# Moving the corner operand's remainder of the seven-product blocks from GpSimd to VectorE

## The diff under test

GpSimd's loop over the corner remainders is gone. VectorE makes the same remainder in `corner_low(q)`, after the remainder of operand 1 of the next block (or `last_low(h, 1)` in a group's last block) and before `rest(q - 1)`. SyncE, ScalarE and TensorE wait for the same counts as before.

```diff
--- before.py
+++ after.py
@@ -793,11 +793,6 @@
                 output(PAIRS - 2)
                 for n in range(S_UP + 3, S_FFN):
                     remainder(SLABS * l + n)
-                for q in range(OPENS[l], FASTQ if l else OPENS[1]):
-                    s = pair_slot(q, 3)
-                    pool.wait_ge(op_hi[3], q + 1)
-                    pool.tensor_tensor(wl[:, s, 0:QT], fast_stage(pair_slab(q) + 1)[:, QT:2 * QT],
-                                       wh[:, s, 0:QT].bitcast(F32), ALU.subtract).then_inc(op_lo[3], 1)
                 if l + 1 < DEPTH:
                     for n in range(S_HEAD, S_HALF + AHEAD):
                         remainder(SLABS * l + n)
@@ -1727,6 +1722,12 @@
                 dve.wait_ge(op_hi[i], q + 1)
                 tt(wl[:, s, :], source, wh[:, s, :].bitcast(F32), SUB).then_inc(op_lo[i], 1)
 
+            def corner_low(q):
+                s = pair_slot(q, 3)
+                dve.wait_ge(op_hi[3], q + 1)
+                tt(wl[:, s, 0:QT], fast_stage(pair_slab(q) + 1)[:, QT:2 * QT], wh[:, s, 0:QT].bitcast(F32), SUB)\
+                    .then_inc(op_lo[3], 1)
+
             def down_low(h, m):
                 s, w = fast_slot(m), 2 * PARTS[h][1] * P
                 dve.wait_ge(wh_ready, plain(h, m) + 1 - RAW)
@@ -1841,6 +1842,7 @@
                         low(1, q + 1)
                     else:
                         last_low(h, 1)
+                    corner_low(q)
                     if q == OPENS[l]:
                         dve.wait_ge(rms_ready, 3 * l + 2)
                         dve.reciprocal(rscol[:], rscol[:]).then_inc(rs_ready, 1)
```

## What the kernel has to compute

```python
D_MODEL, SEQ, DEPTH = 1024, 512, 2
D_FF = ((8 * D_MODEL + 3 * 256 - 1) // (3 * 256)) * 256

def _swiglu(x, w_gate, w_up, w_down):
    return (jax.nn.silu(x @ w_gate) * (x @ w_up)) @ w_down
...
        x = x + (gate_a * branch_a + gate_b * branch_b) @ w_o[l]
        x = x + _swiglu(_rmsnorm(x, norm2_g[l]), w_ffn_gate[l], w_ffn_up[l], w_ffn_down[l])
```

## Where the time went without the edit

| | |
|---|---|
| time, median of 3 runs | 1524.07 us (1523.89 to 1525.61) |
| profiled execution: time, span | 1527.51 us, 1525.7 us |
| granted TensorE clock, mean | 0.992 of full speed |
| PE busy | 1484.4 us (97%) |
| DVE busy | 1161.0 us (76%) |
| ACT busy | 707.4 us (46%) |
| POOL busy | 368.5 us (24%) |
| GpSimd's corner remainders (L799) | 32, 28.3 + 27.2 us |
| VectorE's operand remainders from sums (L1728) | 64, 78.1 us |

### Its profile

One profiled execution on the slowest core, in us unless ns is written; L12 is line 12 of the kernel. 1 busy time (PEld: TensorE's weight loads), 2 busy tenths in 40 slices (PEclk: granted clock), 3 DMA queues, 4 the chain that ended last, 5 costly groups with the idle time before them and its releaser, 6 DMA issues.

```text
span 1525.7 us, 24125 instructions
## 1 busy us (share of the span) xinstructions
PE 1484.4 (97%) x9324; PEld 1236.9 (81%) x9324; DVE 1161.0 (76%) x1610; ACT 707.4 (46%) x1219; POOL 368.5 (24%) x220
## 2 busy tenths in 40 slices
PE   8999999999999999999999999999999999999998
PEld 3555887778799887778888888887787998998997
DVE  5998888678899689886662872586788995896794
ACT  5463168743565621333232413587435652453361
POOL 0000053454211440000344423444542120110010
PEclk9999999999999999999999999999999999999999
DMA  7479720233232332555348632102322323224223
GB/s 252 159 231 317 249 70 1 66 103 109 69 105 93 124 111 78 188 156 169 97 163 288 219 129 90 56 1 70 110 97 70 111 90 132 83 97 138 70 92 117
DMA packets 73505, 189.58 MB, mean 124 GB/s; under 512 B 23600, under 2 KB 32176, under 8 KB 69296
## 3 DMA queue, kind: packets, MB, share of 16 engines
q1 hardware_dynamic: 41952, 145.18, 28.3%
q10 hardware_dynamic: 31440, 42.87, 9.0%
HBM read 155.52 MB, written 32.51 MB: 123 GB/s over the span
## 4 chain that ended last, share of the span: by engine, by line
PE 65%; DVE 19%; DVEq 5%; ACT 4%; issue 4%; ACTq 1%; POOLq 1%; POOL 1%; DMA 0%; SPq 0%
PE ps L2286 17%; PE ps L2288 17%; PE ps L2287 17%; PE ps L2429 7%; DVE wl L1728 3%; PE ps L2523 2%; DVE wsum L1719 1%; PE ps L2468 1%; DVEq L1712 1%; DVE wsum L1721 1%; ACT wh L811 1%; DVEq L1720 1%; PE ps L2500 1%; DVE wl L2242 1%; DVE up L1815 1%
## 5 line engine op out<-in xcount | busy, mean ns | idle before, releaser
L708 POOL TENSOR_TENSOR wl<-stage,wh 128x1024 fp32r<-128x1024 f32 x92 | 239.3, 2607 | 640.5 <-ACT wh L811 453.8
L2286 PE MATMUL ps<-XH,wh 128*128 128x256 f32 x896 | 255.1, 285 | 7.3 <-DVE wl L1728 5.7
L811 ACT ACTIVATE wh<-stage 128x1024 fp32r<-128x1024 f32 (+2 forms) x166 | 166.5, 1008 | 200.2 <-PE ps L2288 94.0
L2288 PE MATMUL ps<-XH,wl 128*128 128x256 f32 x896 | 253.2, 283 | 0.0
L2287 PE MATMUL ps<-XLr,wh 128*128 128x256 f32 x768 | 216.3, 282 | 0.0
L2286 PEld LDWEIGHTS ps<-XH,wh 128*128 128x128 f32 x896 | 170.2, 190 | 10.4 <-DVE wl L1728 6.7
L2288 PEld LDWEIGHTS ps<-XH,wl 128*128 128x128 f32 x896 | 170.4, 190 | 0.0
L2287 PEld LDWEIGHTS ps<-XLr,wh 128*128 128x128 f32 x768 | 145.3, 189 | 0.3
L2429 PE MATMUL ps<-X,slabs 128*128 128x512 f32 x224 | 102.5, 613 | 4.7 <-DMA X<-in_xT 4.7
L2286 PE MATMUL ps<-hid1h,wh 128*128 128x512 f32 x240 | 95.1, 396 | 1.1 <-issue 1.1
L2287 PE MATMUL ps<-hid1l,wh 128*128 128x512 f32 x240 | 94.9, 396 | 0.0
(11 more groups left out here) (372 smaller groups left out, 3731.8 us busy)
## 6 DMA issues: line engine op xcount, KB each, us to landing
stage<-in_stream SPq DMA_DIRECT2D x166, 512.0 KB, 3.5
stage_more<-in_stream SPq DMA_DIRECT2D x46, 512.0 KB, 3.7
CPTR<-ctd_scr ACTq DMA_DIRECT2D x6, 1664.0 KB, 8.2
slabs<-in_stream SPq DMA_DIRECT2D x17, 512.0 KB, 5.4
InT<-in_scr ACTq DMA_DIRECT2D x6, 1024.0 KB, 7.1
ctd_scr<-CPp SPq DMA_DIRECT2D x4, 1152.0 KB, 7.6
in_scr<-BPI SPq DMA_DIRECT2D x4, 1024.0 KB, 4.7
ctd_scr<-CPp ACTq DMA_DIRECT2D x3, 1152.0 KB, 7.7
```

What stands on the lines that cost most here:

```text
L708: pool.tensor_tensor(wl[:, s, :], slab_stage(n), wh[:, s, :].bitcast(F32), ALU.subtract).then_inc(wl_ready, 1)
L811: return act.activation(o, i, ACT.Copy, **kw)
L2286: pe.matmul(o, wt[0], x[0], start=start, stop=False, skip_group_check=onto)
L2288: return pe.matmul(o, wt[1], x[0], start=False, stop=stop, skip_group_check=onto)
```

## Timing with the edit

The edit cost 1.4% of the run time.

| | before | after |
|---|---|---|
| time, median (range) | 1524.84 us (1523.89 to 1529.41, 4 runs) | 1547.8 us (1545.2 to 1550.33, 4 runs) |
| ratio, 95% interval | | 1.0144 (1.0114 to 1.0175) |
| span of the profiled execution | 1525.7 us | 1548.5 us |
| PE busy | 1484.4 us | 1491.1 us |
| DVE busy, instructions | 1161.0 us, 1610 | 1155.0 us, 1642 |

The kernel became slower by about 23 us, or 1.4%. VectorE has 32 operations more and is busy 6 us less. So its amount of work is not what made the kernel slower. Line 1723 after is line 1728 before, 1708 is 1713, 1714 is 1719, 1716 is 1721; the new remainder is line 1728 after.

What follows compares the result with a forecast made beforehand. A loop of VectorE's list and load exceeds TensorE's 9.94 us a block: 26 to 38 us over 24 intervals, less 6 absorbed and 4 returned, net 16 to 28, taken as 18; predicted 1542 us, range 1529 to 1558.

Steps and rivals of the forecast that it cites:

- TensorE and VectorE are nearly level around the change: Where the change acts, TensorE needs about 9.94 us a block; later distances are 10.4 to 10.6 us because VectorE falls behind.
- VectorE loses the hold-up and gets 0.69 us of new work, 0.4 us a block to the good: In VectorE's list, the 1.10 us that GpSimd's remainder costs the sum of L1719 goes; about 0.69 us is added.
- the load then comes late and closes a loop of 11.05 to 11.55 us: Second staged slab, freed at VectorE's list end: 7.86 us less 1.10, plus 0.69, 0.1 to issue, 3.5 to 4.0 load.
- 24 intervals: Groups of 10, 8, 8 and 6 blocks, the first two of each staged ahead, leave 24 intervals paying the loop.
- The gross loss of 26 to 38 us: Over 24 intervals, the loop exceeds TensorE's 9.94 us by 1.1 to 1.6 us a block: 26 to 38 us.
- The 4 us that come back with the hold-up gone: GpSimd's hold-up of VectorE was estimated to cost 4 us before, about 0.5 us in some eight of 32 blocks.
- The point taken inside 16 to 28 us: Whole-run net loss of 16 to 28 us, taken as 18 us since part of the wait overlaps existing idle time.
- The way to a faster kernel, loads that land in time: If second-slab loads land in time after all, VectorE sheds 0.4 us a block, time 1521 us; chance of faster 0.07.

## Looking back

### Why the forecast of a slower kernel was right, and its size a little low

The main cause of the measured loss of 23 us is a closed loop over VectorE's list and the load of a staged slab. VectorE's corner remainder is the last reader of the second slab of a block, and the block after next is loaded into the same slot. At the end of VectorE's list it frees the slot only 1.8 to 2.9 us before VectorE comes to the first sum that needs the load, and the load takes 3.6 us. The changed kernel has 24 waits there (41.4 us), and blocks 11.2 us apart. Three runs show it as the cause. With the remainder's operation left where the change put it, but the load no longer held by it, the kernel took 0.37% less than the one before. With the load alone held back in the kernel before, and no work moved, it took 1.8% more. With the whole change in place, but the remainder two operations earlier in VectorE's list, it took 0.41% less.

- **That TensorE and VectorE are nearly level around the change: right.** The forecast took 9.94 us a block for what TensorE needs, from the distance of two GpSimd remainders. But 9.94 us is what the kernel before took in the mean with the hold-up in it (278.3 us over 28 distances). With GpSimd's remainder cut to 8 columns the mean was 9.83 us, and one pair of blocks took 19.65 us, so the rhythm free of the hold-up is 9.82 us.
- **That VectorE loses the hold-up and gets 0.69 us of new work, 0.4 us a block to the good: right in kind, too high in size.** The sum that had taken 1.79 us takes 0.69 us. But 1.10 us was one block's figure: with GpSimd's remainder cut to 8 columns VectorE's busy time fell from 1161.0 to 1136.4 us, 0.77 us for each of 32 blocks. With the change it fell by 6.0 us, so a block is 0.19 us to the good.
- **That the load then comes late and closes a loop of 11.05 to 11.55 us: right.** The chain shows 11.18 us, with 3.58 us for the load where 3.5 to 4.0 had been taken. The Trainium skill, DMA: Bandwidth & Descriptors, section Anatomy of one DMA, gives about 2.0 us plus the bytes over 436 GB/s, fitted to DMAs of GpSimd's software path. For 512 KB that would be an estimate of 3.2 us; this load, issued by SyncE, took 3.3 us at least, 3.6 us in the loop and 3.8 us in the median, so the estimate is a little low here.
- **24 intervals: right.** There are 24 waits, no more: the first two blocks of each group have their slabs staged ahead.
- **The gross loss of 26 to 38 us: right.** Against the run with the small GpSimd remainder, which has neither hold-up nor loop, the four groups are 12.9, 6.2, 6.2 and 4.0 us longer, 29 us together. By the loop alone it would be 24 x (11.2 - 9.82) = 33 us, so the blocks staged ahead absorbed some 4 us, where 6 had been taken off.
- **The 4 us that come back with the hold-up gone: near in the groups, too low for the run.** Within the groups the run with the small GpSimd remainder gained 3 us. As a whole it gained 0.55% (0.35 to 0.75%), and 5.4 to 6.8 us against runs of the kernel before at the same granted TensorE clock.
- **The point taken inside 16 to 28 us: the step that was low.** Out of a net loss of 16 to 28 us the forecast took 18 us, since "part of the wait overlaps existing idle time", on no row. The groups grew by 26.2 us and the span by 22.8. The waits of 41.4 us do overlap other idle time, but the net had been worked out from the period of the loop, in which such overlap is already counted. Taking it off once more left the point 5 us low. The measured 22.8 us is near the middle of 16 to 28. The measured time, 1547.8 us, lies inside the range given.
- **The way to a faster kernel, loads that land in time: the right condition, priced at about half.** It had been put at 0.4 us a block and 3 us in all. With the same remainder made two operations earlier in VectorE's list, so that the load is issued that much earlier, the kernel took 0.41% (0.25 to 0.58%) less than before, about 6 us, and 4.6 to 6.1 us less at the same granted clock. This goes with the hold-up, which had also been priced too low.

### What to carry to other kernels

An operation that moves to another engine takes with it everything that its end releases. Ask of each moved operation which buffer it is the last to read, when that buffer's next load is then issued, and how far away the first reader of that load is. If the distance is under the time that the load takes, the list and the load form a loop, and its period is to be compared with that of the bounding engine: here 7.6 us from the load's landing to the next issue plus 3.6 us of load against 9.82 us. Here the place in the list decided, not the choice of engine: two places earlier the same operation on the same engine made the kernel faster.

### What the runs showed of the hardware

VectorE and GpSimd were taking turns rather than sharing. In the kernel before, one corner remainder of GpSimd started at 1222.50 us, took 2.11 us and ended at 1224.61. VectorE's timeline around it:

```profile
1222.24 1.22 DVE L1728 TENSOR_TENSOR wl<-stage,wh 128x1024 fp32r<-128x1024 f32 x1
1223.37 1.79 DVE L1719 TENSOR_TENSOR wsum<-stage 128x512 f32<-128x512 f32 x1
...
1233.20 2.26 DVE L1728 TENSOR_TENSOR wl<-stage_more,wh 128x1024 fp32r<-128x1024 f32 x1
```

VectorE's first operation kept its 1.22 us and ended at 1223.46. GpSimd, which had started meanwhile, ended 1.15 us after that; the shortest of its 32 full remainders took 1.29 us, so it too did nearly all its work after VectorE was done. VectorE's second operation ended 0.55 us after GpSimd's end, where it alone takes 0.69 us. One block later the order was reversed: GpSimd's remainder started first, at 1233.09 us, and took 1.29 us; VectorE's operation of 1.22 us started at 1233.20, took 2.26 us and ended 1.08 us after GpSimd's end. Each seems to have waited out the other, and so the hold-up falls now on one line of VectorE and now on another. The Trainium skill, SBUF — State Buffer, section SBUF: two separate sides, says that the two engines' shared ports are held for a whole instruction by whichever starts first, also when VectorE's has two inputs in SBUF, as these do. The times of this trace agree with that, and with GpSimd's operation cut to 8 columns the 1.79 us became 0.69.
